# Transposing the third quarter of the residual behind the first twelve products of a feed-forward phase

## The edit

In `first_step` the four transposes of quarter 2 move from the start of the phase to behind the first twelve products of the first unit, directly ahead of those of quarter 3. The programs of VectorE and ScalarE are unchanged.

```diff
                 def first_step(u):
 
-                    turn_part(n, 2)
                     pe.wait_ge(lo_ready, c0 + 1)
                     pe.wait_ge(xg_ready, BANKS * n + 1)
                     gate_up(u, 0, c0, top)
+                    turn_part(n, 2)
                     turn_part(n, 3)
                     pe.wait_ge(xg_ready, BANKS * n + 2)
                     gate_up(u, 1, c0, top).then_inc(top_used, 1)
```

## The computation

```python
def rms_norm(x, g):
    xf = x.astype(F32)
    y = xf * lax.rsqrt(jnp.mean(xf * xf, axis=-1, keepdims=True) + EPS)
    return (y * g.astype(F32)).astype(x.dtype)

def swiglu(x, w_gate, w_up, w_down):          # widths 1024 -> 2816 -> 1024
    return (jax.nn.silu(x @ w_gate) * (x @ w_up)) @ w_down

for i in range(DEPTH):                         # DEPTH = 4
    x = x + 0.5 * swiglu(rms_norm(x, norm_g[i, 0]), ffn_w_gate[i, 0], ffn_w_up[i, 0], ffn_w_down[i, 0])
    h = rms_norm(x, norm_g[i, 1])
    q, k, v = jnp.split(h @ w_qkv[i], 3, axis=-1)
    ...
    x = x + mix @ w_o[i]
    x = x + 0.5 * swiglu(rms_norm(x, norm_g[i, 2]), ffn_w_gate[i, 1], ffn_w_up[i, 1], ffn_w_down[i, 1])
return rms_norm(x, final_g)
```

## Baseline

| | before |
|---|---|
| median time of 3 runs | 1900.63 us (1899.74 to 1901.65) |
| profiled execution, its own time | 1900.24 us |
| its span in the profile | 1898.3 us |
| TensorE (PE) busy | 1880.6 us, 99% |
| TensorE weight load (PEld) busy | 1591.5 us, 84% |
| VectorE (DVE) busy | 1565.8 us, 82% |
| ScalarE (ACT) busy | 1065.1 us, 56% |
| mean rate from memory and to it | 184 GB/s |

### One profiled run, no edit

One profiled execution on the slowest core, in us unless ns is written; L12 is line 12 of the kernel. 1 busy time (PEld: TensorE's weight loads), 2 busy tenths in 40 slices (PEclk: granted clock), 3 DMA queues, 4 the chain that ended last, 5 costly groups with the idle time before them and its releaser, 6 DMA issues.

```text
span 1898.3 us, 22588 instructions
## 1 busy us (share of the span) xinstructions
PE 1880.6 (99%) x9408; PEld 1591.5 (84%) x9408; DVE 1565.8 (82%) x1389; ACT 1065.1 (56%) x1083; POOL 19.9 (1%) x34
## 2 busy tenths in 40 slices
PE   9999999999999999999999999999999999999998
PEld 8778898888888898778888889988888888998886
DVE  7987568997898778898799975789879997559985
ACT  6555455655565544655556553465555654556653
POOL 0000000000000000100000000000000000000000
PEclk9999999999999999999999999999999999999999
DMA  6456343546254642345625453435562545533542
GB/s 248 200 229 253 142 161 133 200 200 242 96 226 200 234 164 105 153 200 199 266 105 223 199 205 118 173 132 200 199 266 107 226 197 202 180 131 131 228 198 87
DMA packets 49893, 349.09 MB, mean 184 GB/s; under 512 B 6144, under 2 KB 6400, under 8 KB 7936
## 3 DMA queue, kind: packets, MB, share of 16 engines
q1 hardware_dynamic: 49360, 346.54, 47.1%
q10 hardware_dynamic: 432, 1.11, 0.2%
HBM read 346.58 MB, written 1.05 MB: 183 GB/s over the span
## 4 chain that ended last, share of the span: by engine, by line
PE 82%; DVE 12%; ACT 2%; issue 2%; DMA 2%; POOL 0%; SPq 0%; POOLq 0%; ACTq 0%; DVEq 0%
PE work L1274 16%; PE work L1276 16%; PE work L1275 16%; PE acc L1274 9%; PE acc L1276 9%; PE acc L1275 9%; DVE w_lo L743 6%; DMA raw<-stream_dram 2%; PE work L1433 1%; PE acc L1318 1%; DVE extra L756 1%; PE work L1477 1%; ACT w_hi L460 1%; DVE extra L767 1%; PE work L1615 1%
## 5 line engine op out<-in xcount | busy, mean ns | idle before, releaser
L743 DVE TENSOR_TENSOR w_lo<-raw,w_hi 128x2048 fp32r<-128x2048 f32 x327 | 741.2, 2283 | 33.6 <-ACT w_hi L460 33.5
L460 ACT ACTIVATE w_hi<-raw 128x2048 fp32r<-128x2048 f32 x327 | 615.8, 1909 | 124.7 <-DVE raw L763 76.5
L1274 PE MATMUL work<-w_hi,xg 128*128 128x512 f32 x1040 | 411.2, 395 | 1.0 <-DVE xg L1199 1.0
L1276 PE MATMUL work<-w_hi,xg 128*128 128x512 f32 x1040 | 405.5, 390 | 0.0
L1275 PE MATMUL work<-w_lo,xg 128*128 128x512 f32 x1040 | 404.9, 389 | 0.0
L1274 PE MATMUL acc<-w_hi,m_hi 128*128 128x512 f32 x824 | 326.1, 396 | 2.4 <-DVE m_lo L807 2.3
L1276 PE MATMUL acc<-w_hi,m_lo 128*128 128x512 f32 x824 | 321.3, 390 | 0.0
L1275 PE MATMUL acc<-w_lo,m_hi 128*128 128x512 f32 x824 | 320.9, 389 | 0.0
L1276 PEld LDWEIGHTS work<-w_hi,xg 128*128 128x128 f32 x1040 | 195.2, 188 | 41.4
L1274 PEld LDWEIGHTS work<-w_hi,xg 128*128 128x128 f32 x1040 | 195.4, 188 | 39.6 <-issue 1.2
L1275 PEld LDWEIGHTS work<-w_lo,xg 128*128 128x128 f32 x1040 | 195.6, 188 | 38.2
(11 more groups left out here) (200 smaller groups left out, 2209.4 us busy)
## 6 DMA issues: line engine op xcount, KB each, us to landing
raw<-stream_dram SPq DMA_DIRECT2D x303, 1024.0 KB, 5.0
extra<-stream_dram SPq DMA_DIRECT2D x24, 1024.0 KB, 6.9
x<-x_dram SPq DMA_DIRECT2D x2, 512.0 KB, 7.9
raw<-stream_dram ACTq DMA_DIRECT2D x2, 512.0 KB, 7.5
cst<-consts_dram SPq DMA_DIRECT2D x1, 832.0 KB, 6.4
out_dram<-x SPq DMA_DIRECT2D x3, 256.0 KB, 2.4
final_gain<-final_gain_dram SPq DMA_DIRECT2D x1, 512.0 KB, 6.7
out_dram<-wide SPq DMA_DIRECT2D x1, 256.0 KB, 2.8
```

The costliest lines, as they stand in the source:

```text
L460: nc.scalar.activation(w_hi[:, c % RING, :], raw_at(place), ACT.Copy).then_inc(hi_ready, 1)
L743: nc.vector.tensor_tensor(w_lo[:, c % RING, :], raw_at(place), w_hi[:, c % RING, :].bitcast(F32), ALU.subtract).then_inc(lo_ready, 1)
L1274: nc.tensor.matmul(dst, a_hi, b_hi, start=start, stop=False, skip_group_check=skip)
L1276: return nc.tensor.matmul(dst, a_lo, b_hi, start=False, stop=stop, skip_group_check=skip)
```

## Forecast, written ahead of the run

The prediction took TensorE, busy 99% of the span, to bound the kernel. An average 1.1 us over six phases plus 0.4 us after the differential attention made 7 us in all: 1907.6 us, range 1903.5 to 1913.

## Measured

The edit cost 0.62% of the run time.

The changed kernel takes 1912.03 us (median of 4, 1911.46 to 1912.68); the kernel before, run beside it, 1900.36 us (median of 4, 1899.74 to 1901.65). The ratio is 1.0062, with a 95% interval of 1.0047 to 1.0077: the change costs 11.7 us.

A forecast was written before the change was run, and what follows sets the result against it.

The forecast's parts named there:

- The transposes fill a slot in front of the first product that is nearly free: Start of a changed phase: TensorE gains 0.09 us before the first product, pays 0.41 us behind the twelve, 0.3 us lost.
- VectorE's multiply starts 2.3 us later: Third quarter's gain multiply, held in program order until transposes behind twelve products are done, begins near 1250.6, 2.3 us later.
- TensorE waits about 0.4 us for the subtract: Third quarter's xg subtract ends near 1254.0, TensorE wants it near 1253.6: about 0.4 us more waiting.
- TensorE's own loss and that wait make the phase's cost: At a phase's start, TensorE's 0.3 us lost and its wait of about 0.4 us make 0.75 us.
- ScalarE's weight copy and VectorE's chain slip too: Later in the phase: copy slips about 2.2 us; phase loses up to 2 us where it binds, 1.1 us average over six.
- TensorE already waits 1.1 us for a weight split in this stretch: Stretch of ScalarE's next weight copy, before the change: TensorE said to wait 1.1 us for a split, VectorE's chain having little slack.
- 0.4 us in the phase after the differential attention: That phase's split already stands ahead of the gain multiply; estimated loss 0.4 us.
- The way to no slowdown: VectorE's slack takes the delay, paired transposes save about 0.07 us a phase: 1900.1 us; chance of within 0.2% was 0.12.

## Looking back

### Why the prediction was right about the side and the mechanism, and gave too little

The main cause: VectorE works in program order, and its gain multiply of the third quarter now waits for transposes that TensorE issues only behind twelve products. It stands idle for 2.4 us in six of the seven changed phases, and all that is behind it in VectorE's order is late. TensorE, which sets the time, then waits for VectorE as it reaches the second half of the width in all six (1.2 us lost each), and once more further on in three of them (another 1.1 to 1.2 us each). Holding VectorE in that way, with TensorE's order untouched, took 1911.98 us, where the changed kernel took 1912.03 and the kernel before 1900.2.

That VectorE takes its instructions in order is seen in the changed trace: the weight split behind the multiply stayed behind it for the 2.4 us, though it could have run. In the run that had it ahead of the multiply, it started as soon as VectorE came to it. The Trainium skill, page "PSUM — Partial Sum Buffer", section "Engine vs sequencer instructions", says of it that "ScalarE/VectorE/GpSimdE queues are strict FIFO"; the trace agrees, with the 2.37 us of idle time. Where VectorE splits the chunk first, the hold shrinks to 0.20 us.

Point by point:

- *The transposes fill a slot in front of the first product that is nearly free, and cost their 0.41 us behind it, less 0.09 us gained.* The slot was wholly free: the first product started at the same place, with 0.24 us of idle time ahead of it, so nothing was gained and TensorE lost 0.44 us and not 0.3. Both before and after the change the product starts 0.14 to 0.15 us after the end of the VectorE subtract that it waits for; the prediction had put 0.06 us there.
- *VectorE's multiply starts 2.3 us later.* It started 2.46 us later, with the 6.10 us that this phase as a whole was late taken off, and VectorE was idle for 2.37 us before it. Right.
- *TensorE waits about 0.4 us for the subtract as its products reach the second half of the width (the bottom half), so that the start of a phase costs 0.75 us.* It stood idle for 0.50 us there; by the starts of the products the phase was 1.07 us behind, and 1.2 us a dozen products later. This term was too small in all six phases. Here again the product starts 0.14 us after the subtract's end, where the prediction had nothing.
- *Added up, TensorE's own loss and that wait make the phase's cost.* The sum holds for one trace but its terms are not independent. With the transposes left in front and VectorE alone held, the wait was 0.91 us instead of 0.50 and the phase was the same 1.07 us behind. TensorE's 0.44 us hide in a wait for VectorE that would be there anyway. They count where VectorE is hardly held: with the weight split ahead of the gain multiply the change cost 3.1 us in all (1905.79 us against 1902.70 us for that order without the change).
- *ScalarE's weight copy and VectorE's chain slip too, up to 2 us where that binds, 1.1 us on average over six phases.* This is the other term that was mis-sized. The mechanism was right, but the three phases behind an attention lost 2.4 us each, nearly the whole hold, and the three behind a feed-forward phase 1.2 to 1.4 us: 11.0 us over six phases, 1.8 on average. Beyond the 1.2 us of a phase's start, those behind an attention lost 1.1 to 1.2 us more and the others 0.2 us or less; the prediction had 0.35 us more for each of the six. What tells the two kinds apart could be read in the trace before. Behind an attention, two chunks are split ahead of the multiplies that gate the hidden layer, and VectorE has no idle time there, so its delay goes on to a subtract that TensorE then waits 0.80 us for. Behind a feed-forward phase one chunk is split, and VectorE had 1.88 us of idle time ahead of the second of these multiplies. Of that, 0.59 us were left, so its delay ended there, and what such a phase lost is what TensorE had already lost at the bottom half. The prediction read one phase, of the first kind, and put its loss down as a bound instead of as that kind's price.
- *TensorE already waits 1.1 us for a weight split in this stretch.* That was a misreading: the 1.1 us are idle time of the weight load, some 66 us behind the handover. The products stood idle for 0.68 us there, until the hidden layer's subtract (`m_lo`) behind the split was done, and that wait did not grow with the change (0.67 us).
- *0.4 us in the phase after the differential attention.* TensorE lost 0.43 us as its second dozen began, but won it back within the phase: 0.05 us in all. There VectorE's split stands ahead of the multiply, so VectorE was not held.
- *The way to no slowdown: VectorE's slack takes the delay, and transposes done in one group save a switch of 0.07 us in each phase.* The slack ended VectorE's delay in three phases, but only after TensorE had waited at the bottom half, and next to none of the delay was taken up in the other three. No switch was saved: TensorE's first two products start 0.30 us apart before the change and 0.31 us after it, where later ones start 0.23 us apart, though no transposes stand ahead of them any more.

The sum by kind is 3 x 2.4 + 3 x 1.3 + 0.05 = 11.1 us, against 7 in the prediction; the measured difference is 11.7, with about 0.6 left that lies within what the unchanged first phase varies by (-0.03 to 1.16 us in the five traces). 1912.03 us lies in the range of 1903.5 to 1913 us, near its upper end, which was wide enough for two terms that were both too small.

What is not shown: that the two splits are the reason why the phases behind an attention have no slack. That was read from the two traces; no run moved a split from one kind of phase to the other.

### What to carry to other kernels

Before a small piece of work is moved on the engine that sets the time, ask who consumes it and what stands behind that consumer in its own program: 0.41 us of transposes moved by 2.8 us held VectorE for 2.4 us in six phases, and that hold alone gives the whole price. Read the slack of the held engine in each kind of phase, not in one, and where it lies: idle time that comes only behind the place where the main engine waits does not save that wait. A delay is lost nearly whole where there is no slack, and two delays that end at the same wait are not added. If such a piece has to come late, put independent work of the consumer ahead of it, and check what that work had been hiding.

### What the runs showed that was not expected

An order of VectorE that looks better can cost by itself: with the weight split ahead of the gain multiply and nothing else changed, the kernel took 1902.70 us instead of 1900.24. The 2.3 us split had covered ScalarE's rounding between the multiply and the subtract, and without it VectorE waited 0.70 us once more. This cost time only in the three phases after an attention (0.9, 0.5 and 0.8 us), where VectorE has no idle time to take it up; the other four of the seven phases added between -0.15 and 0.13 us.
